# Two output products in seven block products for eight, and TensorE's operands and banks asked for in another order

**Profiler page.** The page is one execution under the profiler, slowest core; times in us unless marked ns, Lnnn a source line. Parts: engine busy times, 40 slices in busy tenths (PEclk is TensorE's granted clock), DMA queues, the critical chain, the costliest instruction groups (busy, mean ns, idle before and its releaser), DMA issues. The chain is left out here.

```text
span 4786.7 us, 46990 instructions
## 1 busy us (share of the span) xinstructions
PE 4564.6 (95%) x18870; PEld 2353.5 (49%) x18870; DVE 1694.5 (35%) x3054; ACT 1025.9 (21%) x1809; POOL 512.3 (11%) x524
## 2 busy tenths in 40 slices
PE   9999999899999999999999999999999996999996
PEld 4444444345545445444444444554688843444443
DVE  4333200245445454425545201452177715000001
ACT  2000000144444444310000000332323303000001
POOL 0000000023222223200000000100043300000000
PEclk9999999999999999999999999999999997999998
DMA  4111210211111110112222210122111105888886
GB/s 133 43 42 43 82 42 31 50 40 38 38 39 38 36 41 23 31 70 88 88 88 88 98 45 24 58 71 71 36 55 55 55 18 225 287 318 315 303 312 219
DMA packets 335224, 452.20 MB, mean 94 GB/s; under 512 B 61617, under 2 KB 263071, under 8 KB 334497
## 3 DMA queue, kind: packets, MB, share of 16 engines
q1 hardware_dynamic: 328944, 427.18, 26.4%
q0 software_dynamic: 4752, 17.30, 1.4%
q10 hardware_dynamic: 1312, 4.72, 0.2%
HBM read 403.00 MB, written 41.95 MB: 93 GB/s over the span
## 5 line engine op out<-in xcount | busy, mean ns | idle before, releaser
L1047 PE MATMUL bank<-hT,ring 128*128 128x512 f32 x1536 | 684.1, 600 | 45.8 <-ACT stdev L1133 18.0
L548 PE MATMUL bank<-ffn_hidden,ring 128*128 128x512 f32 x1408 | 611.8, 593 | 2.7 <-DVE ffn_hidden L623 2.7
L525 PE MATMUL bank<-xT,ring 128*128 128x512 f32 x1280 | 562.4, 592 | 0.0
L1047 PEld LDWEIGHTS bank<-hT,ring 128*128 128x128 f32 x1536 | 289.4, 192 | 400.6 <-issue 342.4
L548 PEld LDWEIGHTS bank<-ffn_hidden,ring 128*128 128x128 f32 x1408 | 267.9, 191 | 339.9 <-issue 336.3
L525 PE MATMUL bank<-hT,ring 128*128 128x512 f32 x960 | 430.1, 594 | 0.0
L525 PEld LDWEIGHTS bank<-xT,ring 128*128 128x128 f32 x1280 | 243.2, 190 | 306.1 <-issue 294.9
L525 PEld LDWEIGHTS bank<-hT,ring 128*128 128x128 f32 x960 | 180.9, 190 | 220.0 <-issue 217.9
L692 DVE SCALAR_TENSOR_TENSOR xT<-bank,xT 128x512 f32<-128x512 f32 x32 | 22.1, 691 | 591.7 <-PE bank L548 591.7
L2889 PE MATMUL bank<-ring,xeT 128*128 128x512 f32 x512 | 227.3, 598 | 0.7 <-ACT xeT L2925 0.7
L324 ACT ACTIVATE squares<-xT 128x512 f32<-128x512 f32 x64 | 40.3, 629 | 870.7 <-DVE xT L692 655.5
(11 more groups left out here) (430 smaller groups left out, 5760.6 us busy)
## 6 DMA issues: line engine op xcount, KB each, us to landing
ring<-in_w_gate SPq DMA_DIRECT2D x64, 1024.0 KB, 12.1
more<-in_w_up SPq DMA_DIRECT2D x64, 1024.0 KB, 10.8
more<-in_w_down SPq DMA_DIRECT2D x64, 1024.0 KB, 4.9
ring<-in_w_ffn_gu SPq DMA_DIRECT2D x44, 1024.0 KB, 5.2
ring<-in_w_in SPq DMA_DIRECT2D x76, 512.0 KB, 3.8
ring<-in_w_mod SPq DMA_DIRECT2D x24, 1024.0 KB, 5.5
ring<-in_w_ffn_down SPq DMA_DIRECT2D x16, 1024.0 KB, 5.0
x_kept<-xT SPq DMA_DIRECT2D x2, 4096.0 KB
```

The source lines that it names most:

```text
L525: last = T.matmul(banks[BANK_OF_PRODUCT[m]][:, :], rows[:, a, :], tokens[:, a, :], start=a == 0, stop=a == HK - 1)
L548: last = T.matmul(k.bank[n][:, :], tile[:, a, c * P:(c + 1) * P], hidden[:, c0 + a, h * HALF:(h + 1) * HALF], start=c0 + a == 0, stop=c0 + ...
L1047: last = T.matmul(b[:, :], tile[:, a, :], k.hT[:, a, h * HALF:(h + 1) * HALF], start=a == 0, stop=a == KC - 1)
```

**Timings so far.**

| what | value |
|---|---|
| median of 3 runs | 4787.05 us (4785.33 to 4788.53) |
| the profiled execution's own time, and its span | 4787.99 us, 4786.7 us |
| PE (TensorE matmul) busy | 4564.6 us, 95% |
| DVE (VectorE), ACT (ScalarE), POOL (GpSimd) busy | 1694.5, 1025.9 and 512.3 us |
| mean granted clock of TensorE | 0.981 |
| L1413, the first output product: records, from the first start to the last | 228, 2008.2 to 2120.2 us |
| L1413, the second | 256, 3836.8 to 3968.7 us |
| PE at L2879 waits for DVE hid L2956 | 7.5 us, 15 times |
| PE at L1614 waits for DVE cT L1655 | 3.7 us, once |
| PE at L2758 waits for DVE picks L2805 | 21.5 us, once |

**Task.**

```python
def first_block(x, ...):
    x = x + FFN_RES * _swiglu(_rmsnorm(x, norm_ffn1), w_ffn1_gu, w_ffn1_down)
    h = _rmsnorm(x, norm_mix)
    xr, gr, q, k, v, ga, gb = jnp.split(h @ w_in, splits, axis=-1)
    ...
    y = jax.nn.sigmoid(ga) * y_lru + jax.nn.sigmoid(gb) * y_att
    x = x + y @ w_out
    return x + FFN_RES * _swiglu(_rmsnorm(x, norm_ffn2), w_ffn2_gu, w_ffn2_down)

def second_block(x, ...):
    ...
    h_lat = h_lat + gt1 * (jnp.concatenate([y_a, y_b], axis=-1) @ w_out_2)
    f_in = rms_norm(h_lat, norm2_g) * (1.0 + sc2) + sh2
    h_lat = h_lat + gt2 * expert_choice_ffn(f_in, w_router, b_router, w_gate, w_up, w_down)
    return rms_norm(h_lat, final_norm_g)

def expert_choice_ffn(h, w_router, b_router, w_gate, w_up, w_down):
    aff = jax.nn.softmax((h @ w_router + b_router), axis=-1)
    gate, idx = lax.top_k(jnp.swapaxes(aff, 1, 2), cap)
    xe = jax.vmap(lambda hb, ib: hb[ib])(h, idx)
    hid = silu(xe @ w_gate) * (xe @ w_up)
    ye = (hid @ w_down) * gate[..., None]
    return scatter_add(idx, ye)
```

**Modification.** Passes 1 and 2 of both output products become a 2x2 block product (two halves of the contraction, two column tiles, two halves of the tokens) in seven products of four matmuls, with four sums of weight blocks for each pass on GpSimd, sixteen operations of token sums for each product on VectorE, and more additions when the banks are emptied. The square sums stand at other places between the matmuls, and the last two of them go into the stage that follows. In the mixer ScalarE empties the banks of `xr`, `gr`, `ga` and `gb` ahead of the exponential of the attention block, and the first projection waits for each half of the tokens by itself. The context's second turn has banks of its own. The router's logits are made in four column strips of 128 tokens each, the first expert's gate and up weights are asked for before the token rows are written, and `hid` is turned in two halves as each is made.

```diff
+AFTER_LAST = (1, 3)
+
+
+def last_sum_pe(k, name, n):
+    stream_pe(k, name, len(ADDED) - 2 + n)
 
 
 def first_bank_free(k, name):
...
@@ -543,7 +546,7 @@
                 if g == 0 and i:
                     T.wait_ge(*s.at("x_added", name, i - 1, n))
                 for a in range(cn):
-                    if g == 2 and a == cn // 2 and 4 * i + n:
+                    if g == 2 and a == cn // 2 and 4 * i + n and not (then in LATE_SUM and 4 * i + n == len(ADDED) - 1):
                         stream_pe(k, then, 4 * i + n - 1)
                     last = T.matmul(k.bank[n][:, :], tile[:, a, c * P:(c + 1) * P],
                                     hidden[:, c0 + a, h * HALF:(h + 1) * HALF],
...
@@ -987,8 +993,7 @@
 
 def mix_pe(k):
     s, T = k.s, k.pe
-    for h in range(NH):
-        T.wait_ge(*s.at("rms_scaled", "mix", h, KC - 1))
+    T.wait_ge(*s.at("rms_scaled", "mix", 0, KC - 1))
 
     def scores(i, b):
         if b == 0:
@@ -1044,6 +1049,8 @@
                     last = T.matmul(b[:, n * P:(n + 1) * P], k.hT[:, a, at:at + P], tile[:, a, :], start=a == 0, stop=a == KC - 1)
         else:
             for a in range(KC):
+                if i == 0 and tag == "xr":
+                    T.wait_ge(*s.at("rms_scaled", "mix", 1, a))
                 last = T.matmul(b[:, :], tile[:, a, :], k.hT[:, a, h * HALF:(h + 1) * HALF], start=a == 0, stop=a == KC - 1)
         last.then_inc(*s.up("proj_full", i, tag, h))
 
...
@@ -1173,33 +1180,42 @@
             A.wait_ge(*s.at("values_full", i - (b == 0), (b - 1) % NBLK))
         A.activation(k.probT[:, 1, :], k.bank[5][:, 0:KR * KCOL], ACT.Copy).then_inc(*s.up("prob_kept_act", i, b))
 
+    def keep_first(i, n):
+
+        if n == 0 and i:
+            through(i - 1, "gb", 1, ACT.Sigmoid, k.sgb)
+        if i == KC:
+            return
+        if n == 1:
+            if i == 0:
+                A.wait_ge(*s.at("mix_clear", 0))
+            through(i, "xr", 0, ACT.Copy, k.xr[:, LEFT:LEFT + SEQ], ("convolved", i - 1, 3) if i else None)
+        elif n == 2:
+            through(i, "xr", 1, ACT.Copy, k.xr[:, LEFT:LEFT + SEQ])
+        elif n == 3:
+            through(i, "gr", 0, ACT.Gelu_apprx_tanh, k.outer[:, :], ("lru_made", i - 1) if i else None)
+        elif n == 4:
+            through(i, "gr", 1, ACT.Gelu_apprx_tanh, k.outer[:, :])
+        elif n == 5:
+            outer_gate(i, 0)
...
+
+
+
+
+OUT_BANKS = 6
+SEVEN_PASSES = (1, 2)
+O_FIRST, O_S2, O_S3, O_S1, O_12, O_22, O_S4 = range(7)
+USE_OF_PASS = (0, 4, 11, 18)
+
+SUMS_BESIDE = {0: {2: (0,), 3: (1, 2)}, 1: {1: (3,)}, 2: {1: (4,), 2: (5,), 3: (6,), 4: (7,)},
+               3: {0: (8, 9), 1: (10, 11, 12), 2: (13,)}}
+
+
+def last_of(j):
+    return O_S4 if j in SEVEN_PASSES else len(PAIRS) - 1
+
+
 def product_sp(k, name, w, before):
     s, sp = k.s, k.sp
     wide = w.rearrange("(k q) n -> q k n", q=P)
     for j in range(D // WCOL):
         tile = k.ring[j % 2][:, :].rearrange("q (k n) -> q k n", k=KC)
         if j >= 2 or before[j]:
-            sp.wait_ge(*(s.at("out_full", name, j - 2, 3) if j >= 2 else s.at(*before[j])))
+            sp.wait_ge(*(s.at("out_full", name, j - 2, last_of(j - 2)) if j >= 2 else s.at(*before[j])))
         sp.dma_start(tile, wide[:, :, j * WCOL:(j + 1) * WCOL]).then_inc(*s.landed(f"ring_in{j % 2}", name, j))
 
 
-OUT_BANKS = 6
+def out_block(k, j, c, kh):
+
+    tile = k.ring[j % 2][:, :].rearrange("q (k n) -> q k n", k=KC)
+    return tile[:, kh * HK:(kh + 1) * HK, c * P:(c + 1) * P]
+
+
+def out_bank(k, use):
+    return k.bank[use % OUT_BANKS]
+
+
+def product_pool(k, name):
+
+    s, G = k.s, k.pool
+    for j in SEVEN_PASSES:
+        a11, a12, a21, a22 = (out_block(k, j, c, kh) for c in range(2) for kh in range(2))
+        s1, s2, s3, s4 = (k.out_weights(j, m) for m in (1, 2, 3, 4))
+        G.wait_ge(*s.at(f"ring_in{j % 2}", name, j))
+        G.tensor_tensor(s1, a21, a22, ALU.add).then_inc(*s.up("out_weights", name, j, 1))
+        G.tensor_tensor(s3, a11, a21, ALU.subtract).then_inc(*s.up("out_weights", name, j, 3))
+        G.wait_ge(*s.at("out_weights", name, j, 1))
+        G.tensor_tensor(s2, s1, a11, ALU.subtract).then_inc(*s.up("out_weights", name, j, 2))
+        G.wait_ge(*s.at("out_weights", name, j, 2))
+        G.tensor_tensor(s4, a12, s2, ALU.subtract).then_inc(*s.up("out_weights", name, j, 4))
 
 
 def product_pe(k, name, rhs, ready, then, early=0):
 
     s, T = k.s, k.pe
+    left, right = slice(0, HALF), slice(HALF, SEQ)
+
+    def sums(j, n):
+        for at in SUMS_BESIDE[j].get(n, ()):
+            stream_pe(k, then, at)
+
+    def plain(j):
+        tile = k.ring[j % 2][:, :].rearrange("q (k n) -> q k n", k=KC)
+        for n, (c, h) in enumerate(PAIRS):
+            if j:
+                seven_before = USE_OF_PASS[j] + n - OUT_BANKS - USE_OF_PASS[j - 1]
+                T.wait_ge(*s.at(*freed(j - 1, seven_before)))
+            for a in range(KC - 1 if j == 0 and n < early else 0, KC):
+                if a == KC // 2:
+                    sums(j, n)
+                last = T.matmul(out_bank(k, USE_OF_PASS[j] + n)[:, :], tile[:, a, c * P:(c + 1) * P],
+                                rhs(a, slice(h * HALF, (h + 1) * HALF)), start=a == 0, stop=a == KC - 1)
+            last.then_inc(*s.up("out_full", name, j, n))
+
+    def freed(j, m):
+
+        if m in (O_12, O_22, O_S4):
+            return "out_added", name, j, m - O_12
+        return "out_step", name, j, {O_FIRST: "first", O_S2: "u", O_S3: "v", O_S1: "more"}[m]
+
+    def in_seven(j):
+        sides = {O_FIRST: (lambda a: out_block(k, j, 0, 0)[:, a, :], lambda a: rhs(a, left)),
+                 O_S2: (lambda a: k.out_weights(j, 2)[:, a, :], lambda a: k.out_tokens(2, a)),
+                 O_S3: (lambda a: k.out_weights(j, 3)[:, a, :], lambda a: k.out_tokens(3, a)),
+                 O_S1: (lambda a: k.out_weights(j, 1)[:, a, :], lambda a: k.out_tokens(1, a)),
+                 O_12: (lambda a: out_block(k, j, 0, 1)[:, a, :], lambda a: rhs(HK + a, left)),
+                 O_22: (lambda a: out_block(k, j, 1, 1)[:, a, :], lambda a: k.out_tokens(4, a)),
+                 O_S4: (lambda a: k.out_weights(j, 4)[:, a, :], lambda a: rhs(HK + a, right))}
+        for m in range(7):
+            before = USE_OF_PASS[j] + m - OUT_BANKS
+            if before >= USE_OF_PASS[j]:
+                T.wait_ge(*s.at(*freed(j, before - USE_OF_PASS[j])))
+            elif j == 2 and before >= USE_OF_PASS[1]:
+                T.wait_ge(*s.at(*freed(1, before - USE_OF_PASS[1])))
+            elif before >= 0:
+                T.wait_ge(*s.at("out_added", name, 0, before))
+            if m in (O_S2, O_S3, O_S1, O_S4):
+                T.wait_ge(*s.at("out_weights", name, j, {O_S2: 2, O_S3: 3, O_S1: 1, O_S4: 4}[m]))
+            if m in (O_S2, O_S3, O_S1, O_22):
+                T.wait_ge(*s.at("out_tokens", name, {O_S2: 2, O_S3: 3, O_S1: 1, O_22: 4}[m], HK - 1))
+            rows, tokens = sides[m]
+            for a in range(HK):
+                if a == HK // 2:
+                    sums(j, m)
+                last = T.matmul(out_bank(k, USE_OF_PASS[j] + m)[:, :], rows(a), tokens(a), start=a == 0, stop=a == HK - 1)
+            last.then_inc(*s.up("out_full", name, j, m))
+
     T.wait_ge(*s.at(*ready))
     for j in range(D // WCOL):
-        tile = k.ring[j % 2][:, :].rearrange("q (k n) -> q k n", k=KC)
         T.wait_ge(*s.at(f"ring_in{j % 2}", name, j))
-        for n, (c, h) in enumerate(PAIRS):
-            use = 4 * j + n
-            if use >= OUT_BANKS:
-                T.wait_ge(*s.at("out_added", name, (use - OUT_BANKS) // 4, (use - OUT_BANKS) % 4))
-            for a in range(KC - 1 if use < early else 0, KC):
-                if a == KC // 2 - 1 and use == early:
-                    for done in range(use - 1):
-                        stream_pe(k, then, done)
-                if a == KC // 2 and use:
-                    stream_pe(k, then, use - 1)
-                last = T.matmul(k.bank[use % OUT_BANKS][:, :], tile[:, a, c * P:(c + 1) * P],
-                                rhs(a, slice(h * HALF, (h + 1) * HALF)), start=a == 0, stop=a == KC - 1)
-            last.then_inc(*s.up("out_full", name, j, n))
+        if j in SEVEN_PASSES:
+            in_seven(j)
+        else:
+            plain(j)
     if then not in LATE_SUM:
-        stream_pe(k, then, len(ADDED) - 1)
-
-
-def product_dve(k, name, scale, then, gain):
+        last_sum_pe(k, then, 0)
+        last_sum_pe(k, then, 1)
+
+
+def product_dve(k, name, rhs, scale, then, gain):
     s, V = k.s, k.dve
+    f, u, v = k.out_parts
+
+    def token_sums():
+        for m, one, two in ((1, lambda a: rhs(a, slice(HALF, SEQ)), lambda a: rhs(a, slice(0, HALF))),
+                            (3, lambda a: rhs(HK + a, slice(HALF, SEQ)), lambda a: rhs(a, slice(HALF, SEQ))),
+                            (2, lambda a: rhs(HK + a, slice(HALF, SEQ)), lambda a: k.out_tokens(1, a)),
```

(215 more changed lines are left out.)

4 lines of the change are left out of this document (removed).

**Predicted.** TensorE was taken to bound nearly the whole program. Terms summed 14 - 6 + 25 + 8 + 8 + 7 + 5 + 4 = 65 us, with some 11 us kept back: 4733 us, range 4708 to 4764 us.

**Effect.** The edit saved 1.6% of the run time.

The changed kernel takes 4708.28 us (median of 4 runs, 4704.74 to 4710.18) against 4786.49 us (4 runs): ratio 0.9835, 95% interval 0.9818 to 0.9852. It is 78 us faster. The prediction was 4733 us, 54 us faster, with a range that began at 4708.

What follows compares the result with a forecast made beforehand.

Steps and rivals of the forecast that it cites:

- The 11 us held back: Whole sum: some 11 us kept back from the 65 for waits that only move to another releaser.
- The mixer's waits: Mixer: emptying banks earlier should free about 25 us of TensorE's waits of 18.0 and 17.1 us.
- the way to a slower time: Attention blocks: ScalarE's new order delays softmax, stalling TensorE 1.5 us in each of 64 blocks, 96 us; ending near 4840 us.
- Seven products for eight: Output products: 16 fewer matmuls save about 14 us; a new stall in the first costs some 6 us.
- Square sums: Later square sums: 8 us to be freed of 18.8 us of waits.
- Mixer start: First projection on half the tokens: 8 us to be freed of a 10.7 us wait.
- Router: Router logits, 15.2 us: narrow matmuls in four column strips overlap, but second half waits for scaled tokens; gain 5 us.
- Gather: Gather of 7.6 us shares DMA engines with weights; with those loaded earlier it gives back about 4 us.
- Turning hid by halves and the context's own banks: Half-wise turning of hid and the context's other banks, 7.5 and 3.7 us in the table, give some 7 us.

**Why the prediction missed: what each step gave.**

The direction was right, the size was not: 54 us were forecast, 78 measured, and the measured median lies on the lower end of the range (4708 us). The step that failed is the price of the mixer's short waits for banks: 35.1 us stood in the list, 25 were counted, and 45 came back. The main cause of the measured outcome is thus the order in which ScalarE empties PSUM banks in the mixer. Put alone into the kernel before, the new order took the time from 4786.3 to 4741.7 us; taken out of the changed kernel, it raised 4708.3 to 4754.1 us. The 11 us held back in the sum come on top; the seven block products, 7 us short of their forecast, hid part of the miss. Only the order, the seven products and the stall in the first output product were changed by themselves in a run. The other steps below are read from one profile of each kernel.

- **The mixer's waits: forecast 25, measured 45 us.** TensorE listed 35.1 us in 14 waits of about 2.5 us for banks of `gr` and `ga`. ScalarE could have read the bank of `gr` 6.4 us before it did; it waited for the exponential of the attention block, did that, a copy and a table load of 1.28 us first. The prediction took 25 of the 35.1 back and gave no reason for leaving out the rest, and then held back 11 us more for waits that might move. None of these did: not one of the 14 is left in the changed kernel. Nor did the softmax suffer, the way to a slower time that the forecast feared: TensorE's waits for the probabilities are 2.6 and 0.6 us before and after. Three parts make the 45. The first is the listed 35.1. The second is 0.26 us around each wait, 3.6 in all: the four records before it last 1.88 us, where without a wait the next group starts 1.72 us after they do, and from the start of the 16 records behind it to the next group it is 7.06 us in place of 6.96. The third is 6.5 us in three iterations that were 1.7, 1.7 and 3.1 us longer than the others. In the longest of these, 16 records behind the waits took 8.83 and 8.56 us for 7.13, with a granted clock of 0.81 and 0.83 over those stretches. The last two weren't in the sum at all. The Trainium skill, on the page "TensorE: Matmul & The Clock Gate", section "What's actually happening", says that the clock of the array is set by how busy it has recently been; the rows of this case agree, as the low clock in the mixer stands behind such waits, though behind only 4 of the 14.
- **Seven products for eight: forecast 14 less 6, measured 14 less 13.** In the second output product they saved 6.8 us (124.0 to 117.2 us), as 16 records of 0.43 us say. In the first, the prediction saw the new wait and its cause, VectorE's sixteen token sums ahead of the first bank's addition, but sized it 6 us. It was 10.0 us, because TensorE had done its first 12 records 5.4 us after the start and the square came at 15.4. The sixteen sums took 14.0 us in place of 11: twelve took 0.6 us each, but the first four took 1.7 us each, side by side with GpSimd's sums of weight blocks; the addition and the square behind them add 1.3. With GpSimd's sums held back until VectorE's were done, those four took 0.6 us as well and the wait was 5.7 us, close to the forecast; so 4.3 us of the 10.0 are the two engines in each other's way. The Trainium skill, page "SBUF — State Buffer", section "SBUF: two separate sides", calls the port pair that the two share an exclusive lock: whichever starts first, a GpSimd operation that reads SBUF or a VectorE operation with two inputs in SBUF, holds it for the whole instruction. The run agrees: side by side the two took 1.7 us a piece, near the 0.6 and 1.3 us of the two one after the other. Another 2.6 us went to the clock, at 1.2 GHz for 5.3 us behind the wait. So the first product grew from 112.0 to 115.7 us, where with all else of the change and plain groups it took 109.6. With the seven products taken out of the changed kernel altogether the total was 4702.2 us against 4708.3, a difference inside the intervals: as it stands, that part of the change, the larger one by lines, gives no gain that the total shows. With two banks drained ahead of the later token sums the first product took 105.9 us and the kernel 4692.2.
- **Square sums: forecast 8, measured about 12.** Their waits did not shrink in total (18.8 and 19.1 us), as the new 10.0 us took the place of others. The new one apart, 9.7 us of them are gone: 1.3 in the first output product, 3.4 of the 6.3 between the second feed-forward and the second block, and 5.0 of 6.2 behind the second output product. In the last group of that product the granted clock had fallen to 0.74, and about 2 us more come from that. The stage from the second output product to the router shows it: 138.1 us before, 131.3 with all of the change but the seven products, 124.1 with them. The stretch of the second feed-forward is 8.4 us shorter mostly because the 2.9 us that are left of the 6.3, and the low clock behind them, now stand in the second block.
- **Mixer start: forecast 8, measured 5.5 us.** The wait for the scaled tokens fell from 10.7 to 5.2 us. No wait for the second half's scales followed.
- **Router: forecast 5, measured 7.9 us.** The logits took 15.2 us for 32 records of 512 columns and take 7.0 us for 128 records of 128 columns in four strips. Waits for the scaled tokens, which the forecast feared, are listed with 0.2 us; but the scaling of `hT` on ScalarE (5.4 us, done just before the last 8 records) now sets the time, so faster logits would gain little more. The Trainium skill, page "TensorE: Matmul & The Clock Gate", section "Measured speedup vs the span model", gives 2.38 times for three column tiles; here four gave 15.2 / 7.0 = 2.2 times, the waits for the last tokens included, at a mean granted clock of 0.91 before and 0.61 after.
- **Gather: forecast 4, measured 3.2 us.** It took 4.45 us for 7.61, with no other DMA traffic as it began, where before the engines moved 409 GB/s during all of it, 3.16 of 3.68 MB through the queue of the weights.
- **Turning hid by halves and the context's own banks: forecast 7 together, measured about 5.** All of it comes from the banks. The wait of 3.7 us for `cT` in the context's second turn is gone, and with the clock that fell behind it the stretch from the first turn to the first product with `cT` takes 16.3 us for 21.5. Turning `hid` by halves gave nothing: the 7.5 us for `hid` are gone, and 6.0 us for ScalarE's copy of `xeT` stand in the same place, 15 times 0.4; the experts take 739.2 us for 739.0. This is the one place where the wait only moved.
- **The 11 us held back** for waits that move were kept from the wrong terms: the waits moved in the experts (7.5 us) and not in the mixer (35.1 us).

Open stays why the clock falls behind some of the mixer's waits and not behind others of the same length: three of seven iterations were longer in the kernel before, four of seven when the old order was put back into the changed kernel. Open stays also the spread of 2 to 4 us in the second block between kernels that are alike there: its stretches of low clock differ from run to run (0.97 and 1.00 in its first 60 us), but no experiment isolated them.

The row behind the gather, of the changed kernel's chain of waits (start us, us, what):

```profile
3959.01 4.45 DMA xe<-f_rows,index
```

**What to carry to other kernels.**

A repeated short wait of TensorE for a bank was worth its listed time in full here, and more, as the engine that empties the bank had its input early and merely did other work first: reordering that engine's program costs no instruction. Before believing in a saving of matmuls, look at what the new operand sums stand in front of in VectorE's queue, above all at the start of a stage whose first groups are short, and at whether GpSimd adds tiles at the same time. Before counting a wait as gained, look at what else is ready only a little earlier at the same place: in the experts the wait for `hid` gave way to one for `xeT` that was almost as long.

**What the runs showed of the hardware.**

- Waits of 2.45 and 2.57 us of TensorE were followed by a stretch of reduced clock in three of seven otherwise equal iterations, and by none in the other four. So the same wait costs 2.5 us in one place and over 4 in another. After the 10.0 us wait the granted clock was 0.50 for 5.3 us.
- No list of waits shows that part. It stands as busy time: in the mixer 1050.5 us before and 1040.3 after for the same 4188 records. Of these 10 us 6.5 are the low clock, and 3.6 the 0.26 us around each of the 14 waits.
- VectorE's fp32 tensor_tensor on 128x512, both sources in SBUF, took 1.7 us where GpSimd's ran beside it and 0.6 us where it did not; three of four of GpSimd's took 1.6 to 1.7 us beside it, and 1.3 us alone. The two went through their queues at one pace, as if they took turns.
